# Half of a recurrence's iterations moved from the attention stage into the projections of a hybrid decoder trunk

## The edit

Each half of the sequence gets its own set of U, UB, T1, T2 and T3, and the iterations are ordered by half: both groups of channels of the first half (iterations 0 and 1), then both of the second half (2 and 3). Iterations 0 and 1 run within the second half's projections: their gate matmuls, as pairs of banks from the ring, behind the first b_x and b_gate tiles and behind the third pair of v tiles; the taps of iteration 0 between the products of the first half's a_val. Iterations 2 and 3 stay in the attention stage, in the places of blocks 0 and 2, their ScalarE operations spread over units 10 to 21 of each. The input gate is no longer formed by an exponential of its own: with ln(1+e^-x) of it in T3 and ln(1-a^2) in T1, one VectorE operation forms 0.5*T1 - T3, and one exponential of that replaces the two of before. The weight loads on GpSimd are issued around its copies and squares in the projections. The constants of the recurrence are formed in the first half's projections.

```diff
@@ -405,12 +406,16 @@
         for i, (g, tq) in enumerate(GROUPS):
             if tq == 0:
                 pe_tiles(pe, l, h, (("b_x", g, 4 + g), ("b_gate", g, 6 + g)))
+            if h and i == 0:
+                pe_gates(pe, l, 0)
             tb = 2 * h + tq
             for j in range(4):
                 pe_proj(pe, ("rope", l, g, tb, j // 2, j % 2), ("in", l, h, 8 + 4 * g + j), h_rhs(tb), h_events(l, "mix_pre", tb), used=tq == 1)
             for j in range(2):
                 pe_v(pe, l, 8 * h + 2 * i + j)
                 weave.tick()
+            if h and i == 2:
+                pe_gates(pe, l, 1)
         for ch in range(2):
             for tq in range(2):
                 for name, w in (("a_gate", 2 + ch), ("a_val", ch)):
@@ -440,16 +445,27 @@
         if l == 0 and h == 0:
             run(act_pre(act, (l, "mix_pre", 0)))
         if h == 0:
+            act_lambda(act, l)
             weave.add(by(act_pre(act, (l, "mix_pre", 1)), 2), 1)
         for i in range(8):
             if i % 4 == 0:
                 act_b(act, l, h, i // 4)
+            if h and i == 0:
+                act_gates(act, l, 0)
+            if h and i == 2:
+                act_share(act, l, 0)
             blk = 8 * h + i
             tile = ("v", l, blk)
             for w in bk.due("act", ("full", tile), *([("v_out", l, blk - 2)] if blk >= 2 else [])):
                 act.wait_ge(*w)
             act.copy(out=VS[:, blk % 2, :, :].rearrange("p a c -> p (a c)"), in_=ps[bk.bank(tile)]).then_inc(
                 *bk.hit("vs", ("v_staged", l, blk), ("emptied", tile)))
+            if h and i in (1, 6):
+                act_beta(act, l, i // 4)
+            if h and i == 5:
+                act_gates(act, l, 1)
+            if h and i == 7:
+                act_share(act, l, 1)
             weave.tick()
             for w in bk.due("act", ("v_staged", l, blk)):
                 act.wait_ge(*w)
@@ -505,10 +521,13 @@
                     weave.add(by(dve_pre(dve, (l, "mix_pre", 1)), 3))
                 dve_rope(dve, l, h, g, tq, qk)
                 weave.tick()
+                if h:
+                    dve_lru(dve, l, 2 * i + qk)
         weave.finish()
         if h:
             dve_taps(dve, l)
         if h == 0:
+            dve_lambda(dve, l)
             for w in bk.due("dve", *stored(l, 0), *moved(l, 0)):
                 dve.wait_ge(*w)
             dve.memset(UPB[:, :, 0:32], 0.0).then_inc(*bk.hit("glu", ("upad", l)))
@@ -521,6 +540,29 @@
+                if h == 0:
+                    dve_tap(dve, l, 0, 2 * ch + tq)
+                elif ch:
+                    dve_recur(dve, l, 1, 2 + tq)
+
+    def dve_lru(dve, l, n):
+
+        if n == 1:
+            dve_recur(dve, l, 0, 0)
+        if n == 2:
+            dve_recur(dve, l, 0, 1)
+            dve_tap(dve, l, 1, 0)
+        if n == 3:
+            dve_tap(dve, l, 1, 1)
+            dve_recur(dve, l, 0, 2)
+        if n == 4:
+            dve_tap(dve, l, 1, 2)
+            dve_tap(dve, l, 1, 3)
+            dve_recur(dve, l, 0, 3)
+        if n == 6:
+            dve_recur(dve, l, 1, 0)
+        if n == 7:
+            dve_recur(dve, l, 1, 1)
 
     def dve_taps(dve, l):
 
@@ -573,6 +615,14 @@
+        pool_feed(pool, wts.index[("in", l, 1, 9)])
+        pool_ub(pool, l, 0)
+        pool_feed(pool, wts.index[("in", l, 1, 11)])
+        pool_a2(pool, l, 0)
+        pool_feed(pool, wts.index[("in", l, 1, 15)])
+        pool_ub(pool, l, 1)
+        pool_feed(pool, wts.index[("in", l, 1, 1)])
+        pool_a2(pool, l, 1)
@@ -729,8 +779,8 @@
             if 0 <= k < 16:
                 pe_conv(pe, l, tb, k // 8, k % 8)
-            if 10 <= k < 14:
-                pe_gate(pe, l, tb, k - 10)
@@ -769,7 +819,18 @@
     def it_at(it):
 
-        return it // 2, it % 2
+        return it % 2, it // 2
+
+    def pe_gates(pe, l, it):
+        ch, hf = it_at(it)
+        for a in range(2):
+            tile = ("lru", l, it, a)
+            b, emptied = bk.open_tile(tile, 2)
+            for w in bk.due("pe", *emptied, ("gw", l), ("ub", l, it)):
+                pe.wait_ge(*w)
+            for tq in range(2):
+                mm = pe.matmul(ps[b + tq], GW[:, 2 * a + ch, :], UBS[hf][:, tbs(tq)], start=True, stop=True)
+            mm.then_inc(*bk.hit("full", ("full", tile), *([("lru_full", l, it)] if a else [])))
@@ -800,7 +861,7 @@
+        for w in bk.due("act", ("full", tile), *([("attn", l, (n - 2) // 4, (n - 2) % 4)] if n >= 2 else [("lru_out", l, 1)])):
             act.wait_ge(*w)
@@ -816,14 +877,25 @@
-            if 10 <= k < 14:
-                act_gate(act, l, tb, k - 10)
-            if 14 <= k < 18:
-                act_decay(act, l, tb, k - 14)
+            it = 2 + tb // 2
+            if tb % 2 == 0 and 10 <= k < 14:
+                act_gate(act, l, it, k - 10)
+            if tb % 2 == 0 and k == 14:
+                act_gate_ln(act, l, it, 0)
+            if tb % 2 == 0 and k == 15:
+                act_gate_exp(act, l, it)
+            if tb % 2 == 0 and k == 17:
+                act_decay(act, l, it)
+            if tb % 2 == 0 and k == 18:
+                act_gate_ln(act, l, it, 1)
+            if tb % 2 == 0 and k == 19:
+                act_beta(act, l, it)
+            if tb % 2 == 0 and k == 21:
+                act_share(act, l, it)
@@ -861,73 +933,107 @@
+    def act_gates(act, l, it):
+
+        ch, hf = it_at(it)
+        for a in range(2):
+            tile = ("lru", l, it, a)
+            for w in bk.due("act", ("full", tile), ("lam", l), *([("lru_out", l, 0)] if it else [])):
+                act.wait_ge(*w)
+            act.activation(out=(T1S, T3S)[a][hf], in_=pair(bk.bank(tile)), func=AF.Exp, bias=CST[:, 8 + 2 * a + ch:9 + 2 * a + ch], scale=-1.0).then_inc(
+                *bk.hit("gate", ("gate_e", l, it, a), ("emptied", tile)))
+        act_gate_ln(act, l, it, 0)
+        act_gate_exp(act, l, it)
+        act_decay(act, l, it)
+        act_gate_ln(act, l, it, 1)
...
+    def act_gate_ln(act, l, it, a):
+
+        t = (T1S, T3S)[a][it // 2]
+        for w in bk.due("act", ("gate_e", l, it, a)):
+            act.wait_ge(*w)
+        act.activation(out=t, in_=t, func=AF.Ln, bias=ONEAP, scale=1.0).then_inc(*bk.hit("gate", ("gate_l", l, it, a)))
+
+    def act_gate_exp(act, l, it):
+
+        t = T1S[it // 2]
+        for w in bk.due("act", ("gate_l", l, it, 0)):
+            act.wait_ge(*w)
+        act.activation(out=t, in_=t, func=AF.Exp, scale=-1.0).then_inc(*bk.hit("gate", ("gate", l, it)))
+
+    def act_decay(act, l, it):
 
         ch, hf = it_at(it)
-        if n in (0, 2):
-            a = n // 2
-            t = (T1, T3)[a]
-            for w in bk.due("act", ("gate_e", l, it, a)):
-                act.wait_ge(*w)
-            act.activation(out=t, in_=t, func=AF.Ln, bias=ONEAP, scale=1.0).then_inc(*bk.hit("gate", ("gate_l", l, it, a)))
-            for w in bk.due("act", ("gate_l", l, it, a)):
-                act.wait_ge(*w)
-            act.activation(out=t, in_=t, func=AF.Exp, scale=-1.0).then_inc(*bk.hit("gate", ("gate", l, it, a)))
-        elif n == 1:
-            for w in bk.due("act", ("gate", l, it, 0)):
-                act.wait_ge(*w)
-            act.activation(out=T2, in_=T1, func=AF.Exp, scale=CST[:, 4 + ch:5 + ch]).then_inc(*bk.hit("decay", ("decay", l, it)))
...
+    def act_beta(act, l, it):
+
+        t = T1S[it // 2]
+        for w in bk.due("act", ("a2", l, it)):
+            act.wait_ge(*w)
+        act.activation(out=t, in_=t, func=AF.Ln, bias=ONEAP, scale=-1.0).then_inc(*bk.hit("beta", ("b_ln", l, it)))
+
+    def act_share(act, l, it):
+
+        t = T3S[it // 2]
+        for w in bk.due("act", ("share_ln", l, it)):
+            act.wait_ge(*w)
+        act.activation(out=t, in_=t, func=AF.Exp).then_inc(*bk.hit("beta", ("share", l, it)))
+
+    def pool_ub(pool, l, it):
+
+        before = [("lru_full", l, it - 1)] if it % 2 else [("full", ("norm", (l - 1, "ffn_post", 1)))] if it == 0 and l else []
+        for w in bk.due("pool", ("u", l, it, 3), *before):
+            pool.wait_ge(*w)
+        pool.tensor_copy(out=UBS[it // 2], in_=US[it // 2]).then_inc(*bk.hit("ub", ("ub", l, it)))
...
+    def pool_a2(pool, l, it):
+
+        hf = it // 2
+        for w in bk.due("pool", ("decay", l, it)):
+            pool.wait_ge(*w)
+        pool.tensor_tensor(out=T1S[hf], in0=T2S[hf], in1=T2S[hf], op=ALU.mult).then_inc(*bk.hit("a2", ("a2", l, it)))
@@ -976,55 +1082,65 @@
-            if 18 <= k < 21:
-                dve_recur(dve, l, tb, k - 18)
+            if tb % 2 == 0 and k in (20, 22, 23, 25):
+                dve_recur(dve, l, 2 + tb // 2, (20, 22, 23, 25).index(k))
         for tb in range(NTB):
             k = t - PERIOD * tb
-            if 0 <= k < 4:
-                dve_tap(dve, l, tb, k)
+            if tb % 2 == 0 and 0 <= k < 4:
+                dve_tap(dve, l, 2 + tb // 2, k)
...
+            if it % 2:
+                before = [("ub", l, it - 1), ("biu", l, it - 1)]
+            elif hf:
```

(81 more changed lines are left out.)

14 lines of the change are left out of this document (4 added, 10 removed).

## The program it belongs to

```python
D_MODEL, SEQ, DEPTH = 1024, 2048, 2
LRU_WIDTH, LRU_HEADS, LRU_C = 256, 4, 8.0

def rg_lru(x, w_a, b_a, w_i, b_i, lam):
    xh = x.reshape(B, S, LRU_HEADS, C // LRU_HEADS)
    r = sigmoid(einsum('bshi,hij->bshj', xh, w_a).reshape(B, S, C) + b_a)
    i = sigmoid(einsum('bshi,hij->bshj', xh, w_i).reshape(B, S, C) + b_i)
    log_a = -LRU_C * r * softplus(-lam)
    a = exp(log_a)
    bterm = sqrt(-expm1(2.0 * log_a)) * (i * x)
    # h[t] = a[t] * h[t-1] + bterm[t], as an associative scan
    ...
    return h

def griffin_recurrent_mixer(b_x, b_gate, cw, cb, w_a, b_a, w_i, b_i, lam):
    u = causal_dwconv(b_x, cw, cb)          # 4 taps
    h = rg_lru(u, w_a, b_a, w_i, b_i, lam)
    return h * gelu(b_gate)

def mixing(x):                              # one layer's first sub-layer
    h = rms_norm(x, g_mix_pre)
    a_val, a_gate, b_x, b_gate, q, k, v = split(h @ w_in)
    y_a = conformer_conv_mixer(a_val, a_gate, ...)    # 31 taps, layer norm, silu
    y_b = griffin_recurrent_mixer(b_x, b_gate, ...)
    y_c = dilated_attention_mixer(q, k, v, cos, sin)  # 8 heads, 3 patterns
    return x + rms_norm(concatenate([y_a, y_b, y_c]) @ w_out, g_mix_post)
```

## Where the time went without the edit

| | |
|---|---|
| time, median of 3 | 2252.22 us (2251.63 to 2572.01) |
| the profiled execution | 2255.2 us; span of its slowest core 2253.6 us |
| TensorE, ScalarE, VectorE, GpSimd busy | 92%, 52%, 52%, 22% of the span |
| second half's projections, first layer | about 119 to 196 us |
| attention stage, first layer | about 196.7 to 400 us |
| attention stage, second layer | about 1292 to 1495 us |
| VectorE on taps and recurrence in the first attention stage | 15.3 + 3.3 + 7.2 + 5.9 + 5.9 + 4.9 + 4.8 + 0.3 us, four iterations |
| one scan of the recurrence on VectorE | 2.94 us |
| one exponential of a unit on ScalarE | 0.95 us |

### Profiler output for the unedited kernel

One profiled execution on the slowest core, in us unless ns is written; L12 is line 12 of the kernel. 1 busy time (PEld: TensorE's weight loads), 2 busy tenths in 40 slices (PEclk: granted clock), 3 DMA queues, 4 the chain that ended last, 5 costly groups with the idle time before them and its releaser, 6 DMA issues.

```text
span 2253.6 us, 34507 instructions; the slowest of 8 cores (2236.8 to 2253.6 us)
## 1 busy us (share of the span) xinstructions
PE 2081.8 (92%) x12640; PEld 962.1 (43%) x12640; DVE 1177.5 (52%) x1137; ACT 1176.8 (52%) x1587; POOL 495.2 (22%) x532
## 2 busy tenths in 40 slices
PE   4999988999989999999988998889998999999995
PEld 1444444455434444444433444445543444444342
DVE  2643453263649750887055544333733888069713
ACT  2314886676555532665232178777755564255521
POOL 1111111110014430454111111111100444135420
PEclk9998998999999999999999999899999999999997
DMA  9576212862024643566467642076400455446633
GB/s 220 102 137 130 54 46 85 178 103 38 1 30 70 92 73 55 95 117 111 72 107 165 127 111 58 12 206 94 84 11 1 70 75 91 75 70 99 113 58 100
DMA packets 147395, 199.22 MB, mean 88 GB/s; under 512 B 59680, under 2 KB 82464, under 8 KB 147232
## 3 DMA queue, kind: packets, MB, share of 16 engines
q0 software_dynamic: 67456, 114.40, 34.8%
q1 hardware_dynamic: 62880, 78.42, 11.4%
q10 hardware_dynamic: 16896, 4.20, 0.9%
HBM read 273.12 MB, written 20.97 MB: 130 GB/s over the span
## 4 chain that ended last, share of the span: by engine, by line
PE 64%; ACT 10%; DVE 8%; issue 7%; SPq 6%; DMA 3%; POOL 1%; DVEq 0%; ACTq 0%; POOLq 0%
PE psum L343 22%; PE psum L1324 13%; PE psum L1142 5%; PE psum L1167 5%; SPq L607 3%; PE psum L681 3%; PE psum L332 3%; SPq L1049 3%; PE psum L675 2%; PE psum L205 2%; PE psum L217 1%; PE psum L720 1%; ACT PP L793 1%; DVE HA L284 1%; DVE XA L305 1%
## 5 line engine op out<-in xcount | busy, mean ns | idle before, releaser
L343 PE MATMUL psum<-HB,WS 128*128 128x512 bf16 x1408 | 312.1, 382 | 13.1 <-DVE GT L1381 7.9
L343 PE MATMUL psum<-HA,WS 128*128 128x512 bf16 x1408 | 308.9, 380 | 10.3 <-ACT RS L229 6.0
L1324 PE MATMUL psum<-G,WD 128*128 128x512 bf16 x1408 | 308.5, 379 | 0.0
L382 ACT ACTIVATE SQY<-psum 128x1024 bf16<-128x1024 f32 x96 | 98.3, 1024 | 363.5 <-PE psum L1324 250.4
L1422 POOL TENSOR_TENSOR G<-GT,UU 128x1024 bf16<-128x1024 f32 x88 | 217.0, 2466 | 203.7 <-ACT GT L1356 130.2
L1377 DVE SCALAR_TENSOR_TENSOR GT<-psum,PAR,GT 128x1023 f32<-128x1023 f32 x88 | 112.5, 1279 | 242.9 <-ACT GT L1346 242.6
L343 PEld LDWEIGHTS psum<-HB,WS 128*128 128x128 bf16 x1408 | 136.9, 98 | 185.3 <-issue 26.1
L343 PEld LDWEIGHTS psum<-HA,WS 128*128 128x128 bf16 x1408 | 137.2, 98 | 178.2 <-issue 15.8
L1324 PEld LDWEIGHTS psum<-G,WD 128*128 128x128 bf16 x1408 | 137.8, 98 | 166.1
L361 POOL DMA_DIRECT2D WS<-w_up x176 | 98.3, 559 | 465.3 <-PE psum L343 363.7
L793 ACT ACTIVATE PP<-psum 128x1024 bf16<-128x1024 f32 (+2 forms) x128 | 119.9, 949 | 41.1 <-PE psum L681 39.3
(11 more groups left out here) (161 smaller groups left out, 3160.3 us busy)
## 6 DMA issues: line engine op xcount, KB each, us to landing
WS<-w_up POOLq DMA_DIRECT2D x176, 256.0 KB, 4.2
WD<-w_dn POOLq DMA_DIRECT2D x64, 352.0 KB, 4.4
WS<-w_in POOLq DMA_DIRECT2D x64, 256.0 KB, 5.2
VR<-vd SPq DMA_DIRECT2D x24, 512.0 KB, 5.1
XA<-xT SPq DMA_DIRECT2D x16, 512.0 KB, 12.8
XB<-xT SPq DMA_DIRECT2D x16, 512.0 KB, 15.0
WS<-w_out POOLq DMA_DIRECT2D x32, 256.0 KB, 5.2
WK<-w_mkv POOLq DMA_DIRECT2D x16, 512.0 KB, 11.7
```

The source lines that it names most:

```text
L343: mm = pe.matmul(ps[b + tq], WS[:, s, kc, :], rhs(kc, tq), start=kc == 0, stop=kc == 7)
L1324: mm = pe.matmul(ps[b + tq], WD[:, n % 3, i, :], G[:, gc, tbs(tq)], start=gc == 0, stop=gc == NGC - 1)
```

## A guess before measuring

TensorE was taken to remain the bound, so at best some 20 us a layer could go. Two layers of about -9 (attention) + 4.5 (projections), or -9 us, gave 2243 us, range 2226 to 2259.

## On the chip

New time over old: 0.989, so faster.

The changed kernel takes 2228.5 us (median of 4, 2226.05 to 2228.99), 24 us less than the 2252.2 us of before; the ratio is 0.989, with a 95% interval of 0.9877 to 0.9902. Some executions of most kernels were slower by up to 14%, with one die at a lower granted clock (0.81 instead of 0.98); all times and ratios here leave those out, and in the executions beside the experiments the kernel before took 2253.2 us. One run of each kernel is traced; the slowest core's span is 2224.4 us, against 2253.6 before.

The account below looks back on a forecast made before the run.

Parts of the forecast that it names:

- those named as the largest: Attention stage, TensorE's largest waits: for the exps, 6.3 and 0.8 us, and for an OS copy, 4.4 us.
- dropped exponential: Attention stage and projections: one exponential fewer in each iteration, among seven ScalarE operations near 1.1 us.
- the attention stage's saving: Attention stage: shorter waits behind ScalarE and VectorE, with the gate matmuls that leave, save 8 to 10 us a layer.
- Standing time of TensorE: Attention stage: TensorE stands 17.8 us a layer; its waits behind ScalarE and VectorE halve or better.
- Gate matmuls that left: Attention stage: eight of sixteen gate matmuls leave, saving 3.3 us at most.
- a few us either way: Granted clock, 0.92 in the first attention stage: may move the time a few us either way.
- ScalarE's fullness: Attention stage: ScalarE is full in stretches, 34.4 of 40 us at 300 to 340, where TensorE has 33.8.
- The projections' cost: Second half's input projections: eight gate matmuls paid, plus short stalls and weight-load delays, 4 to 5 us a layer.
- The feared stalls: Projections: tiles emptied later by VectorE, above all behind the 2.94 us scan, and GpSimd's later weight loads add short stalls.

## Review

### Why the prediction was wrong in size

Forecast was a gain of 9 us, 2243 us with a range of 2226 to 2259; measured was 2228.5 us, a gain of 24. The direction held, and the time lies inside the range, near its end. The mechanism held in part: TensorE's waits behind ScalarE and VectorE fell, but not those named as the largest. The gain was undersized by more than half.

**Main cause of the measured outcome.** The gain is made in the attention stages: 202.7 to 184.9 and 199.0 to 182.2 us (medians of eight cores), 34.6 us in all, of which the stages around them take some back. Two things make it. Moving two iterations into the projections, with the rest left dense, gave 23.3 us of the 34.6 (12.1 and 11.2), and 2239.4 us. Spreading the two that stay gave the rest, and 2228.8 us even with the dropped exponential put back. The shares depend on the order: thinning all four iterations in place, with nothing moved, gave 28.8 us of the 34.6 (14.2 and 14.6) by itself. In the first layer it cut the time in which TensorE stands from 17.6 to 7.5 us, the move alone to 12.2, both together to 7.0 (medians of eight cores). What the move adds to the thinning there is 3.6 us, the size of the eight gate matmuls that leave (3.5). What both do, as the rows are read here, is to shorten the runs of recurrence work that stand in an engine's queue ahead of the small operation that TensorE needs next. A stretch of the timeline of before shows such a run on VectorE (start us, us, engine, line):

```profile
332.32 1.81 DVE L1010 TENSOR_TENSOR T<-T,T 128x1024 f32<-128x1024 f32 x1
...
334.23 2.94 DVE L1013 TENSOR_TENSOR_SCAN T<-T,T 128x1024 f32<-128x1024 f32 x1
...
337.10 1.25 DVE L998 SCALAR_TENSOR_TENSOR U<-BX,PAR,U 128x1024 f32<-128x1024 f32 x1
...
338.27 0.14 DVE L1019 COPY CST<-T 128x1 f32<-128x1 f32 x1
338.34 1.21 DVE L1020 TENSOR_TENSOR BG<-T,BG 128x1024 bf16<-128x1024 f32 x1
339.47 1.27 DVE L998 SCALAR_TENSOR_TENSOR U<-BX,PAR,U 128x1024 f32<-128x1024 f32 x1
340.67 0.68 DVE L932 COPY OS<-psum 128x512 f32<-128x512 f32 x1
...
341.49 1.07 PE L701 MATMUL psum<-P,VR 128*64 128x32 bf16 x32 [4.37 <-DVE OS L932]
```

VectorE works without a break for 8 us on a product, a scan, the taps of the next iteration and the gate's product; the copy of 0.68 us that empties TensorE's bank stands behind them all, and TensorE stands for 4.37 us.

**The step that failed: the attention stage's saving, put at 8 to 10 us a layer.** It was 17.8 and 16.8. On the slowest core its parts in the first layer are:

- Standing time of TensorE: forecast to halve or better; it fell from 17.6 to 6.9 us, by 10.7 (in the second layer from 18.5 to 7.0).
- Gate matmuls that left: forecast 3.3 us at most; they went from 6.6 to 3.1 us busy, 3.5. The forecast counted 17.8 us of standing time; half of that and 3.3 make 12 already, so the 8 to 10 written down was below its own terms.
- TensorE's other busy time: left out of the sum but for "a few us either way"; it fell by another 3.5 us in the first layer (7.0 in all less 3.5) and by 1.0 in the second. The granted clock of the stage rose from 0.92 to 0.95 and from 0.97 to 0.98. Before, its mean was 0.81 from 340 to 376 us, behind the stretch from 322 to 340 in which TensorE was busy for only 13.4 of 18 us. Less standing time came with less time at the lower of the two clock levels. With the four iterations thinned in place, where all gate matmuls stay, a core with a nearly full record (2337 matmuls of 2341) shows the same: 180.65 us busy instead of 185.09, at a clock of 0.95. That it was this order of cause is read from the rows; no run changed the clock alone.

**The load was read where the order mattered.** The argument went by ScalarE's fullness (34.4 of 40 us in one stretch) and named the waits on exponentials as the largest to be cut. They went from 7.1 to 6.8 us. What fell were waits on VectorE's copy of the values' bank (OS), on ScalarE's logarithm of the exponentials' sum (R) and on its copy of a convolution bank (AC): 4.4, 3.5 and 2.7 us, all gone. Taking load away did less: with ScalarE's work in two iterations cut to an eighth the attention stages were 5.8 and 6.0 us shorter, by fewer waits on exponentials, and with VectorE's 3.3 and 3.6. Thinning all four iterations in place, with 149.0 us of ScalarE instead of 152.5, gave 14.2 and 14.6 us. The narrowed operations also made the runs in those two iterations shorter, so load without run length was not tested.

**The projections' cost, put at 4 to 5 us a layer, was 3.7 and 1.6.** The feared stalls hardly came. The gate matmuls cost 2.0 us and a wait of 1.5 for the bf16 copy of U; the waits for emptied banks and for weights stayed at 4.2 us in the first layer, and VectorE took its work mostly out of time in which it had waited for TensorE (24.8 us before, 11.8 after). In all that is 5.3 us where 9 were forecast, an error on the same side as the one in the gain. The last FFN was 2.6 us longer than before (516.0 against 513.4), which no run explains.

**What the prediction didn't see: why the move is needed at all.** The thinning alone makes the attention stages nearly as short as the whole change does, and gains nothing: 2257.0 us, ratio 1.0011. Its last iteration ends with the stage, the reload of x's second half waits for it (18.0 us on VectorE's product) and is issued half a microsecond behind the stage's end, where before it was 6.6 us ahead of it, and the loads that TensorE needs next are stuck with that reload: the memory tokens landed after 20.8 us instead of 4.1, and the output projection and cross-attention took 259.8 and 258.6 us instead of 245.1 and 245.5. With the memory tokens loaded first, and the reload 10 us later still, it took 2244.1 us, and TensorE then waited 9.6 us for the output projection's weights. In the changed kernel the last iteration sits a block earlier, SyncE has no wait for it, the reload is issued at 368 us, 17 us ahead of the stage's end, and the next stage takes 244.8 and 245.6 us. With the move alone, whose last iteration sits there too, it takes 246.2 and 245.8. No run moved the reload and nothing else, so that its time is what counts is read from the rows and these stages. So the two parts of the change are not a sum: thinning is worth nothing alone and 11 us behind the move.

**The dropped exponential** was counted as a gain of about 1 us of ScalarE an iteration; put back in the changed kernel it cost nothing (2228.8 us).

What stays open: how much of the 14 us in place is due to ScalarE's new places, how much to VectorE's, which were spread together, and how much to the four exponentials dropped there, which were put back only in the changed kernel; and how much of the attention stage's gain is the clock's own.

### What to carry to other kernels

When an engine runs its queue in order beside the bottleneck, count not only its load but the longest run of side work that stands ahead of the operation that the bottleneck needs next, and cut that run; here spreading the work was worth 14 us a stage with nearly the same load. Before calling a shorter stage a gain, look at what is released by its last operations: a large reload that comes free only at the stage's end can delay the small loads behind it, and here all that the stage gained was given back. Moving work to an earlier stage pays where the engine there is waiting for the bottleneck anyway, and it also brings forward what the work releases.

### What the runs showed of the hardware that was not expected

VectorE's operations of one shape took different times, and the longer ones ran while GpSimd was at work. Before the change the scan over 1024 columns took 2.94 us and the product of T3 and T1 1.80 us. Both ran at the time of GpSimd's squares of the layer norm, as in this stretch:

```profile
332.01 3.02 POOL L921 TENSOR_TENSOR SQY<-AC 128x512 bf16<-128x512 f32 x2 [6.93 <-DVE AC L960]
332.32 1.81 DVE L1010 TENSOR_TENSOR T<-T,T 128x1024 f32<-128x1024 f32 x1
```

In the changed kernel the scans stand elsewhere and take 2.28 and 2.35 us. With the move alone the same program has both: 2.28 us for the scans in the projections and 2.87 for those at the dense places, and 1.22 and 1.78 us for the product.

```profile
L1130 DVE TENSOR_TENSOR_SCAN T1b<-T2b,CST,T3b 128x1024 f32<-128x1024 f32 x4 | 11.5, 2869 | 0.7 <-DVE T3b L1126 0.7
L1130 DVE TENSOR_TENSOR_SCAN T1a<-T2a,T3a 128x1024 f32<-128x1024 f32 x4 | 9.1, 2280 | 0.0
L1126 DVE TENSOR_TENSOR T3b<-T3b,T1b 128x1024 f32<-128x1024 f32 x4 | 7.1, 1780 | 0.0
...
L1126 DVE TENSOR_TENSOR T3a<-T3a,T1a 128x1024 f32<-128x1024 f32 x4 | 4.9, 1221 | 2.6 <-ACT T1a L993 2.6
```

The two squares of GpSimd took 3.02 us together there, and 2.03 in the changed kernel, where VectorE ran beside them only for the first 0.15 us:

```profile
244.13 2.03 POOL L1028 TENSOR_TENSOR SQY<-AC 128x512 bf16<-128x512 f32 x2
```

The Trainium skill, page "SBUF — State Buffer", section "SBUF: two separate sides", says that VectorE's operations with two SBUF inputs and GpSimd's share a pair of ports under an exclusive lock: who starts first holds it for its whole operation. The rows agree with operations that take turns. The product starts 0.31 us into the first square and is 0.6 us longer than alone (1.81 against 1.22), about the square's remaining 0.7. The second square then ends at 335.03, 0.9 us behind the product's end at 334.13. The scan, started at 334.23, is 0.66 us longer than alone, about the rest of that square. So some 1.2 us of each such run on VectorE agree with this overlap. In the changed kernel an operation of the product's shape takes 1.23 us and the scan 2.35 at their new places. The overlap is not gone but has moved in part: two squares from 286.9 us on again took 3.02 us together, and the tap beside them on VectorE 1.81 us instead of 1.27. It is read from the overlap in time; no run took GpSimd's work away alone.
